# The second feed-forward's up-projection in seven block products, its 3x3 convolution read from PSUM

## The diff under test

ffn2's first pair stays as it was. Each of the other 21 pairs is formed as seven block products of four 128x128 tiles by 256 tokens, as in ffn1; GpSimd lays the four sums of weights for each pair (512 elements a partition each), and VectorE makes the combinations of the tokens once at the start. ScalarE copies four partial results out of PSUM; VectorE adds three quarters together in PSUM. The padded grids go away: ScalarE writes the centre tap of the convolution straight from PSUM, and VectorE adds the other eight taps, reading PSUM on the part of the grid that lies inside (7 or 8 rows by 63 or 64). The sums of quarters for pair n + 1 stand after the fourth tap of pair n, the gating of pair n - 1 after the second. PSUM banks rotate in threes. GpSimd lays the first two sums of weights for down2, in place of VectorE, and the weight ring has six slots through ffn2 and down2.

```diff
-WIDE = ("ffn1", "down1", "pleproj", "ple")
+WIDE = ("ffn1", "down1", "pleproj", "ple", "ffn2", "down2")
...
+                    if j == 0 and third:
+                        third(eng)
...
                 for j in range(12):
+                    if j + 1 < ahead:
+                        continue
+                    if j + 1 == ahead > 1:
+                        eng.wait_ge(summed, s0 + 4 * ahead)
...
+        cacc = r11.take(2, 2, 8, 64)
+        csil = r11.take(S)
...
+            def bank_y(n):
+                return ps[n % 3]
+
+            def bank_z(n):
+                return ps[3 + n % 3]
+
+            def bank_x(n):
+                return ps[6 + n % 2][:, lo]
+
+            kinds = ("11", "s1", "s2", "12", "s4")
+
...
             def pe(eng, steps):
-                linear_pe(eng, u0, 2 * FT, lambda k: hT[:, k, 0:S], free, ready=ready)
+                def half(dst, w, rhs, start=True, stop=True):
+                    for k in range(4):
+                        last = eng.matmul(dst, w[:, k, :], rhs(k), start=start and k == 0, stop=stop and k == 3,
+                                          skip_group_check=True)
+                    return last
+
+                unit_landed(eng, u0)
+                product(eng, held(u0), lambda k: hT[:, k, 0:S], bank_z(0), ready).then_inc(units_done, 1)
+                unit_landed(eng, u0 + 1)
+                product(eng, held(u0 + 1), lambda k: hT[:, k, 0:S], bank_y(0)).then_inc(units_done, 1)
+                for n in range(1, FT):
+                    u, y, z, ws = u0 + 2 * n, bank_y(n), bank_z(n), wsum2[:, n % 2]
+                    summed = s0 + 4 * (n - 1)
+                    unit_landed(eng, u)
+                    if n >= 3:
+                        eng.wait_ge(convolved, 2 * (n - 3) + 2)
+                    half(y[:, lo], held(u), lambda k: hT[:, k, lo], stop=False).then_inc(made, 1)
+                    eng.wait_ge(f1_sums, summed + 1)
+                    eng.wait_ge(hX_put, hx0 + 4)
+                    half(z[:, hi], ws[:, 0], lambda k: hX2[0][:, k, :], stop=False).then_inc(made, 1)
+                    eng.wait_ge(f1_sums, summed + 3)
+                    eng.wait_ge(hX_put, hx0 + 8)
+                    eng.wait_ge(kept, 4 * (n - 1) + 1)
+                    half(y[:, lo], ws[:, 1], lambda k: hX2[1][:, k, :], start=False, stop=False).then_inc(made, 1)
+                    if n >= 3:
+                        eng.wait_ge(taken, 3 * (n - 3) + 2)
+                    half(bank_x(n), held(u)[:, 4:8], lambda k: hT[:, 4 + k, lo]).then_inc(made, 1)
+                    eng.wait_ge(f1_sums, summed + 4)
+                    eng.wait_ge(hX_put, hx0 + 16)
+                    eng.wait_ge(kept, 4 * (n - 1) + 3)
+                    half(y[:, lo], ws[:, 2], lambda k: hT[:, k, hi], start=False, stop=False).then_inc(units_done, 1)
+                    half(z[:, hi], ws[:, 3], lambda k: hT[:, 4 + k, hi], start=False).then_inc(made, 1)
+                    unit_landed(eng, u + 1)
+                    eng.wait_ge(kept, 4 * (n - 1) + 4)
+                    half(y[:, lo], held(u + 1)[:, 4:8], lambda k: hX2[2][:, k, :], start=False).then_inc(units_done, 1)
 
             def act(eng, steps):
-                def grids(i, f):
-                    for j in (2 * f, 2 * f + 1):
-                        eng.wait_ge(units_done, u0 + 4 * i + j + 1)
-                        eng.wait_ge(conv_used, 4 * i + j + 1)
-                        eng.copy(pad[:, j, 1:9, 1:65], ps[j].rearrange("p (y x) -> p y x", y=8)).then_inc(padded, 1)
-                        eng.wait_ge(padded, 4 * i + j + 1)
-                        eng.sem_inc(free, 1)
-
-                def silu(i, f):
-                    eng.wait_ge(convolved, 4 * i + 2 * f + 1)
-                    eng.wait_ge(used, 2 * i + f + 1)
-                    eng.activation(csil[:, f, :], cacc[:, 2 * f].rearrange("p y x -> p (y x)"), ACT.Silu,
-                                   bias=fcb[:, bass.ds(2 * i + f, 1)]).then_inc(silued, 1)
...
+                def centre(n):
+                    for side, bank in ((0, bank_z(n)), (1, bank_y(n))):
+                        if n == 0:
+                            eng.wait_ge(units_done, u0 + side + 1)
+                        else:
+                            eng.wait_ge(taken, 3 * (n - 1) + 2 + side)
+                        if n >= 2:
+                            eng.wait_ge(gated, n - 1)
+                        eng.activation(cacc[:, n % 2, side].rearrange("p y x -> p (y x)"), bank, ACT.Copy,
+                                       scale=fcw[:, 4, n + FT * side:n + FT * side + 1]).then_inc(centred, 1)
+
+                def silu(n):
+                    eng.wait_ge(convolved, 2 * n + 1)
+                    if n:
+                        eng.wait_ge(gated, n)
+                    eng.activation(csil, cacc[:, n % 2, 0].rearrange("p y x -> p (y x)"), ACT.Silu,
+                                   bias=fcb[:, n:n + 1]).then_inc(silued, 1)
+
+                def keep(to, src, n):
+                    if n >= 3:
+                        eng.wait_ge(taken, 3 * (n - 3) + 3)
+                    eng.copy(to[n % 2], src).then_inc(kept, 1)
+
+                for n in range(1, FT):
+                    centre(n - 1)
+                    eng.wait_ge(made, after("11", n))
+                    keep(head2, bank_y(n)[:, lo], n)
+                    eng.wait_ge(made, after("s1", n))
+                    keep(five2, bank_z(n)[:, hi], n)
+                    if n >= 2:
+                        silu(n - 2)
+                    eng.wait_ge(made, after("s2", n))
+                    keep(mid2, bank_y(n)[:, lo], n)
+                    eng.wait_ge(units_done, u0 + 2 * n + 1)
+                    keep(tail2, bank_y(n)[:, lo], n)
+                centre(FT - 1)
+                silu(FT - 2)
+                silu(FT - 1)
 
...
-                def taps(i, f):
-
-                    for j in (2 * f, 2 * f + 1):
-                        eng.wait_ge(padded, 4 * i + j + 1)
-                    for tap in range(9):
-                        for j in (2 * f, 2 * f + 1):
-                            w = fcw[:, tap, bass.ds(2 * i + f + FT * (j % 2), 1)]
-                            src = pad[:, j, tap // 3:tap // 3 + 8, tap % 3:tap % 3 + 64]
-                            if tap == 0:
-                                steps.did(eng.tensor_scalar(cacc[:, j], src, w, None, ALU.mult))
+                def tokens():
+                    for q in range(4):
+                        ready(eng, q)
+                        eng.tensor_tensor(hX2[0][:, q, :], hT[:, q, hi], hT[:, q, lo], ALU.subtract).then_inc(hX_put, 1)
+                    for q in range(4):
+                        ready(eng, 4 + q)
+                        eng.wait_ge(hX_put, hx0 + q + 1)
+                        eng.tensor_tensor(hX2[1][:, q, :], hT[:, 4 + q, hi], hX2[0][:, q, :], ALU.subtract)\
+                           .then_inc(hX_put, 1)
+                    for q in range(4):
+                        eng.wait_ge(hX_put, hx0 + 4 + q + 1)
+                        eng.tensor_tensor(hX2[2][:, q, :], hT[:, 4 + q, lo], hX2[1][:, q, :], ALU.subtract)\
+                           .then_inc(hX_put, 1)
+                    eng.wait_ge(units_done, u0 + 2)
+                    for q in range(4):
+                        eng.tensor_tensor(hT[:, q, hi], hT[:, 4 + q, hi], hT[:, q, hi], ALU.subtract).then_inc(hX_put, 1)
+
+                def quarters(n):
+                    y, z = bank_y(n), bank_z(n)
+                    eng.wait_ge(kept, 4 * (n - 1) + 3)
+                    eng.wait_ge(made, after("s4", n))
+                    eng.tensor_tensor(z[:, hi], z[:, hi], mid2[n % 2], ALU.add).then_inc(taken, 1)
+                    eng.tensor_tensor(z[:, lo], bank_x(n), head2[n % 2], ALU.add).then_inc(taken, 1)
+                    eng.wait_ge(kept, 4 * (n - 1) + 4)
+                    eng.wait_ge(units_done, u0 + 2 * n + 2)
+                    eng.tensor_tensor(y[:, hi], five2[n % 2], tail2[n % 2], ALU.add).then_inc(taken, 1)
+
+                def gate(n):
+                    eng.wait_ge(convolved, 2 * n + 2)
+                    eng.wait_ge(silued, n + 1)
+                    eng.scalar_tensor_tensor(act2T[:, n, :], cacc[:, n % 2, 1].rearrange("p y x -> p (y x)"),
+                                             fcb[:, FT + n:FT + n + 1], csil, ALU.add, ALU.mult).then_inc(gated, 1)
+
+                def convolve(n, between):
+                    taps = [tap for tap in range(9) if tap != 4]
+                    for t, tap in enumerate(taps):
+                        dy, dx = tap // 3 - 1, tap % 3 - 1
+                        to = (slice(None), slice(max(0, -dy), 8 - max(0, dy)), slice(max(0, -dx), 64 - max(0, dx)))
+                        of = (slice(None), slice(max(0, dy), 8 + min(0, dy)), slice(max(0, dx), 64 + min(0, dx)))
+                        for side, bank in ((0, bank_z(n)), (1, bank_y(n))):
+                            acc = cacc[:, n % 2, side][to]
```

(213 more changed lines are left out.)

## The computation

```python
def conv2d_grid(u, w, rows):
    b, t, ch = u.shape
    g = u.reshape(b, rows, GRID_W, ch)              # 8 x 64
    y = lax.conv_general_dilated(g, w[:, :, None, :], (1, 1), "SAME",
                                 dimension_numbers=("NHWC", "HWIO", "NHWC"),
                                 feature_group_count=ch)
    return y.reshape(b, t, ch)
...
x = x + g1 * y
h = modulate(rms_norm_2(x, norm2_g[l]), sh2, sc2)
# conv_ffn: z = h @ ffn_w_up; z = conv2d_grid(z, ffn_conv_w) + ffn_conv_b
#           a, b = split(z, 2); return (silu(a) * b) @ ffn_w_down
x = x + g2 * conv_ffn(h, ...)
```

## The kernel as it stood

| what | value |
|---|---|
| median of 3 runs | 1921.46 us (1918.32 to 1922.24) |
| the profiled execution's own time | 1916.31 us |
| its span in the trace | 1914.5 us |
| mean granted TensorE clock | 0.979 |
| PE busy | 1811.7 us (95%) |
| DVE busy | 960.1 us (50%) |
| ACT busy | 502.0 us (26%) |
| POOL busy | 306.4 us (16%) |

### Profiler output for the unedited kernel

How to read it: one execution, slowest core, us unless ns; L and a number is a source line. 1 busy time by engine, 2 the same in 40 slices (tenths; PEclk the granted TensorE clock), 3 DMA queues, 4 the chain that set the end, 5 groups by cost and what they waited for, 6 DMA issues and landing times.

```text
span 1914.5 us, 35490 instructions
## 1 busy us (share of the span) xinstructions
PE 1811.7 (95%) x14918; PEld 1202.8 (63%) x14918; DVE 960.1 (50%) x1920; ACT 502.0 (26%) x1056; POOL 306.4 (16%) x372
## 2 busy tenths in 40 slices
PE   7999999999999999999999979888898999998997
PEld 3445675588888888743555468888643444444886
DVE  3560442334444423233231577666615899899433
ACT  4021562211111100134112644444403222221001
POOL 1150011101111100011000074554010011101100
PEclk9999997999999999999999989999999999998999
DMA  6521101343343334432312000000121222221232
GB/s 214 177 73 48 56 2 55 119 167 119 123 132 111 121 132 133 131 121 75 125 55 72 23 3 5 4 5 4 52 77 58 76 76 76 77 77 55 88 99 77
DMA packets 43595, 157.89 MB, mean 82 GB/s; under 512 B 4984, under 2 KB 5640, under 8 KB 42424
## 3 DMA queue, kind: packets, MB, share of 16 engines
q1 hardware_dynamic: 37152, 132.14, 21.5%
q10 hardware_dynamic: 6296, 23.58, 3.3%
HBM read 150.96 MB, written 6.31 MB: 82 GB/s over the span
## 4 chain that ended last, share of the span: by engine, by line
PE 75%; DVE 10%; issue 9%; ACT 3%; DVEq 1%; DMA 0%; POOL 0%; SPq 0%; ACTq 0%; POOLq 0%
PE psum L364 21%; PE psum L1382 14%; PE psum L1557 13%; PE psum L1242 6%; DVE mem L2908 4%; PE psum L2313 2%; PE psum L2317 2%; PE psum L1029 2%; DVE mem L2503 1%; PE psum L622 1%; PE psum L1010 1%; PE psum L1191 1%; PE psum L997 1%; PE psum L2079 1%; DVE mem L2916 1%
## 5 line engine op out<-in xcount | busy, mean ns | idle before, releaser
L364 PE MATMUL psum<-mem 128*128 128x512 f32 (+1 forms) x1568 | 652.1, 576 | 17.9 <-DMA mem<-in_units 10.8
L364 PEld LDWEIGHTS psum<-mem 128*128 128x128 f32 x1568 | 297.6, 191 | 361.1 <-issue 342.2
L1557 PE MATMUL psum<-mem 128*128 128x256 f32 x1232 | 274.3, 383 | 11.7 <-DVE mem L1297 11.7
L1382 PE MATMUL psum<-mem 128*128 128x256 f32 x1232 | 274.2, 382 | 2.5 <-issue 2.5
L1557 PEld LDWEIGHTS psum<-mem 128*128 128x128 f32 x1232 | 234.5, 191 | 49.3 <-DVE mem L1297 12.5
L1382 PEld LDWEIGHTS psum<-mem 128*128 128x128 f32 x1232 | 232.1, 190 | 40.5 <-issue 7.6
L2908 DVE SCALAR_TENSOR_TENSOR mem<-mem 128x512 f32<-128x512 f32 x352 | 239.3, 755 | 0.0
L1242 PE MATMUL psum<-mem 128*128 128x512 f32 x256 | 114.1, 606 | 3.1 <-DVEq L2825 1.9
L1309 POOL TENSOR_TENSOR mem<-mem 128x256 f32<-128x256 f32 x22 | 16.4, 745 | 582.3 <-DVE mem L2916 308.2
L1242 PEld LDWEIGHTS psum<-mem 128*128 128x128 f32 x256 | 49.2, 194 | 67.4 <-issue 62.1
L419 POOL TENSOR_TENSOR mem<-mem 128x512 f32<-128x512 f32 x24 | 30.4, 1266 | 367.9 <-ACT mem L403 367.6
(11 more groups left out here) (383 smaller groups left out, 2112.5 us busy)
## 6 DMA issues: line engine op xcount, KB each, us to landing
mem<-in_units SPq DMA_DIRECT2D x246, 512.0 KB, 3.6
mem<-in_cw ACTq DMA_DIRECT2D x2, 2048.0 KB, 10.9
mem<-in_wn ACTq DMA_DIRECT2D x1, 2048.0 KB, 9.2
bias_tiles<-bias_scratch ACTq DMA_DIRECT2D x1, 2048.0 KB
mem<-bias_tiles ACTq DMA_DIRECT2D x1, 2048.0 KB
mem<-in_xT ACTq DMA_DIRECT2D x1, 2048.0 KB, 9.5
x_scratch<-mem ACTq DMA_DIRECT2D x1, 2048.0 KB, 8.9
mem<-x_scratch ACTq DMA_DIRECT2D x1, 2048.0 KB, 7.7
```

Source lines behind the costliest of these rows:

```text
L364: last = pe.matmul(dst, w[:, k, :], rhs(k), start=(k == 0), stop=(k == 7))
L1382: last = eng.matmul(dst, w[:, k, :], rhs(k), start=start and k == 0, stop=stop and k == 3, skip_group_check=True)
L1557: ins = eng.matmul(dst, w[:, k, :], rhs(k0 + k), start=opens and first and k == 0, stop=closes and last_ and k == k1 - k0 - 1, skip_group_ ...
```

## Expected

The prediction took TensorE to bound ffn2, with VectorE just below it. About 30 us from ffn2's products and some 15 us from the passage to down2, together about 45 us, gave 1877 us, range 1865 to 1900.

## On the chip

Faster: a run takes 2.6% less time than it did.

The kernel after takes 1868.93 us (median of 4 runs, 1864.17 to 1874.07) against 1919.89 us before: ratio 0.9738, 95% interval 0.9705 to 0.977, about 50 us less. Its span in the trace is 1866.4 us, against 1914.5 us.

A forecast was written before the change was run, and what follows sets the result against it.

The forecast's parts named there:

- some 30 us from ffn2's products: ffn2: seven block products for 21 pairs bring a pair to 12.2 to 12.5 us, saving about 30 us.
- some 15 us from the passage to down2: Start of down2: TensorE's waits of 8.37 and 3.34 us and slow stretches behind them go, some 15 us.
- TensorE stays the limit: ffn2: TensorE, 13.8 us a pair before, needs about 12.0 to 12.2; as limit it saves 34 us over 21 pairs.
- A pair at 12.2 to 12.5 us: ffn2: expected time of each pair with seven block products, a saving of about 30 us.
- the chain through SiLU has little slack: ffn2: SiLU awaits the last tap, ahead of a copy the fifth product needs; well under 1 us of slack.
- VectorE at 11.9 us a pair, just below TensorE: ffn2: VectorE's taps 9.8 us, three quarter sums 1.3 and gating 0.75 make 11.9 us a pair.
- the third sum of quarters: ffn2, VectorE: one of three quarter sums a pair, which together were put at 1.3 us.
- Taps that read PSUM are not held up by GpSimd: ffn2, VectorE: taps read only one operand from SBUF, so slowing beside GpSimd held unlikely; 16 taps put at 9.8 us.
- the 1940 us that the forecast gave for taps that suffer: ffn2: if GpSimd slows PSUM taps, VectorE needs over 15 us a pair, kernel near 1940 us; held unlikely.
- two parts of down2 (about 24 us) cover the last pair's convolution (about 20 us): Passage to down2: two parts, about 24 us, cover the last convolution, about 20 us; with early sums, some 15 us.

## Review

### Why the prediction was right, and where it missed

The forecast was 1877 us (1865 to 1900), as some 30 us from ffn2's products and some 15 us from the passage to down2. The time was 1868.93 us, a ratio of 0.9738, and the main cause is the one named: 21 pairs of ffn2 with seven block products in place of eight. With eight products put back and all else of the change kept, the kernel took 1902.33 us and ffn2's matmuls 305.0 us, against 270.5 us (16.1 + 254.4) with seven and 304.4 us before. So ffn2's products gave 33.9 us, and the passage to down2 another 16.3 us.

- **TensorE stays the limit.** Right. It takes 12.11 us a pair where it took 13.84, and it never waits between the products of ffn2. With GpSimd's weight sums cut to a few elements VectorE gained idle time (it waited 9.9 us for TensorE over 20 pairs) and the pace stayed at 254.4 us for 21 pairs.
- **A pair at 12.2 to 12.5 us, since the chain through SiLU has little slack.** Mis-sized: the slack was taken for a wait, and the step came out 0.1 to 0.4 us above the measured 12.11 us. The copy behind SiLU ended in time, TensorE had no idle time, and ffn2 gave 33.9 us in place of about 30.
- **VectorE at 11.9 us a pair, just below TensorE.** It came out full, 12.11 us almost without a gap. Sixteen taps take 9.8 us as forecast (12 in 7.25 and 4 in 2.54 us). The missed term is the third sum of quarters, put at 0.43 us: it reads both operands from SBUF, and beside GpSimd it takes 1.12 us. The forecast had the warning in hand, as it held that sums with both operands in SBUF are slowed beside GpSimd (1.21 us in place of 0.69), and did not apply it to this sum. TensorE's pace did not feel it.
- **Taps that read PSUM are not held up by GpSimd, as they read one operand from SBUF.** Right, and the gain hangs on it. With the taps put on copies in SBUF the kernel took 1947.88 us in one run, more than before the change and near the 1940 us that the forecast gave for taps that suffer: a tap beside a sum of GpSimd took some 1.5 us in place of 0.6, and TensorE waited 54.8 us. The Trainium skill, "GPSIMD Engine Reference", section "Specifications", names such a condition: GpSimd shares its SBUF interfaces with VectorE, and contention arises, among others, with VectorE instructions that have two SBUF inputs. The trace agrees: twelve taps from PSUM take 7.25 us beside GpSimd's work and 7.26 us without.
- **The passage gives 15 us: GpSimd lays the first sums for down2 early, and two parts of down2 (about 24 us) cover the last pair's convolution (about 20 us).** Right in size (16.3 us: 137.9 + 11.7 us of matmuls and waits before, 133.3 after) and in both conditions: the last combinations of ffn2's results end 21.5 us after down2 starts. The early sums are only half of it. Put alone into the kernel before, they gave a ratio of 0.9976: the two waits went, but the sums and the taps on SBUF slowed each other, the last combinations ended 33.7 us after down2's start, and a wait of 9.35 us for them took the place of the others. With early sums and taps on PSUM together, eight products kept, down2 had no wait and the kernel stood at 0.9922. Taps on PSUM without the early sums were not tried, nor the larger weight ring alone.

### What to carry to other kernels

When two engines are busy all the time, take work off one of them and see whether the pace moves; here a full VectorE was not the limit. Before giving GpSimd more work beside VectorE, look at where VectorE's operands lie: elementwise work with one operand in PSUM ran beside GpSimd at full speed, with both in SBUF it took over twice as long. A wait taken off an engine's path is worth its length only if what it hid ends earlier too.

### What was not expected of the hardware

- VectorE and GpSimd seem to take turns instruction by instruction when VectorE reads two operands from SBUF. In the kernel after, the third sum of quarters starts at 1560.62 us, 0.44 us into an instruction of GpSimd that runs to 1561.46, and ends at 1561.75; a pair later it starts at 1572.73, GpSimd's ends at 1573.56 and the sum at 1573.85. Both times it ends 0.29 us after GpSimd. With GpSimd's weight sums cut, a third sum meets a shorter instruction of GpSimd that ends at 1568.14 us, and ends at 1568.43, again 0.29 us later. That it waits for the end of GpSimd's instruction is read from these times, not shown by a run.
- GpSimd suffers as well: one sum of 512 elements took 4.73 us beside taps on SBUF, where 1.27 us is usual.
- Reading PSUM cost the taps nothing: four took 2.54 us from PSUM and, with GpSimd idle, 2.57 us from SBUF; the sum that they add to lay in SBUF both times. The Trainium skill, "VectorE: DVE Perf Modes", section on the TRN2 errata, lists 120 cycles of fixed cost for a PSUM source against 58 for SBUF. By that table, as an estimate, 16 taps would cost 1.0 us more a pair from PSUM; the measurement decides, and it shows no such difference.
